# Later splits and epilogues in the product loops of a three-block transformer kernel, and the memory output made in pairs of units

## The edit

Four things are changed. Units whose inner dimension is shorter than 2048 (`mem_out`, `br_rwkv`, `br_mla`, `mla_*`) get the later place of the epilogue that `wide` products have. Products with that place and with a split, driven by `all_units`, run unit j-1's split between quarters 2 and 3 of unit j. Block 1's `gate2a` becomes the product beside the memory attention, and `mem_q` goes ahead of `mem_k` and `mem_v`; `gate2b` is cut into four single units, each followed by two units of `mem_out`. The residual of block 1 is loaded right after the attention's last output.

```diff
-        add("gate2a", 4); add("mem_k", 2); add("mem_v", 2); add("mem_q", 2); add("gate2b", 4); add("mem_z", 2)
-        add("mem_out", 8, 4); add("w_out", 8)
+        add("mem_q", 2); add("mem_k", 2); add("mem_v", 2); add("gate2a", 4); add("mem_z", 2)
+        for c in range(4):
+            add(f"gate2b{c}", 1); add(f"mem_out{c}", 2, 4)
+        add("w_out", 8)
...
+        def unit_work(eng, quarter, g0, i2, j, epilogue, split, late, lagged):
             quarter(eng, at, g, 2)
+            if lagged and not (type(i2) is int and i2 + j == 0):
+                split(i2, j - 1)
             quarter(eng, at, g, 3)
...
             if late:
                 epilogue(i2, j)
-            split(i2, j)
+            if not lagged:
+                split(i2, j)
...
+            first = 1 if lagged and looped >= 4 else 0
+            for u in range(2 * first):
+                unit_work(eng, quarter, g0, 0, u, epilogue, split, late, lagged)
...
-                with eng.Fori(0, looped // 2, 1) as i:
+                with eng.Fori(first, looped // 2, 1) as i:
...
+            if lagged:
+                split(n - 1 - (n - 1) % 2, (n - 1) % 2)
...
+                s.late = wide or units[s.g0][2] < DC
+                s.lagged = s.late and (split is not None or feeds is not None)
...
-                if part == 3 and not s.wide:
+                if part == 3 and not s.late:
                     epilogue(eng, u - u % 2, u % 2)
...
-            products(G("gate2a", H, "sig", dst=Tm, bias=("b_gate", 32), wide=True),
-                     G("mem_k", MH, "copy", after=True, dst=MQ, wide=True), G("mem_v", MH, "copy", dst=MVn, natural=True),
-                     G("mem_q", H, "copy", dst=MQ, at=4, scale=float(128 ** -0.5), wide=True))
+            products(G("mem_q", H, "copy", dst=MQ, at=4, scale=float(128 ** -0.5), wide=True),
+                     G("mem_k", MH, "copy", after=True, dst=MQ, wide=True), G("mem_v", MH, "copy", dst=MVn, natural=True))
...
-                                        side=(G("gate2b", H, "sig", dst=Tm, at=8, bias=("b_gate", 40), wide=True),))
+                                        side=(G("gate2a", H, "sig", dst=Tm, bias=("b_gate", 32), wide=True),))
...
-                     G("mem_out", pair(8, 6, 8, 12), "mul_add", after=True, dst=Y, src=Tm, split=(arena_r[4], arena_r[2])),
+            by_pairs = [g for c in range(4) for g in (
+                G(f"gate2b{c}", H, "sig", dst=Tm, at=8 + 2 * c, bias=("b_gate", 40 + 2 * c), wide=True),
+                G(f"mem_out{c}", pair(8, 6, 8, 12), "mul_add", after="mem_z" if c == 0 else False, dst=Y, at=4 * c, src=Tm, split=(arena_r[4], arena_r[2]), groups=8 if c == 3 else None))]
...
-                     loads_after=(o_done, MEM_HEADS), dve_pre=lambda dve: dve.wait_ge(oc_done, MEM_HEADS))
+                     loads_after=(oc_done, MEM_HEADS), loads_at=0, dve_pre=lambda dve: dve.wait_ge(oc_done, MEM_HEADS))
```

More of the change, by code:

```diff
@@ L277, in rest_of_weights @@
             nc.vector.tensor_tensor(ring_lo[slot][:, part], ring[slot][:, part], w_hi[q % 2][:, 0:size].bitcast(F32), ALU.subtract).then_inc(lo_ready, 1)
-        def unit_work(eng, quarter, g0, i2, j, epilogue, split, late):
+        def unit_work(eng, quarter, g0, i2, j, epilogue, split, late, lagged):
             more = g0 + j + 1 + (i2 if type(i2) is int else 0) < len(units)
@@ L293, in unit_work, with all_units @@
                 epilogue(i2, j)
-            split(i2, j)
-        def all_units(eng, quarter, g0, n, epilogue, split, late=False):
+            if not lagged:
+                split(i2, j)
+        def all_units(eng, quarter, g0, n, epilogue, split, late=False, lagged=False):
             other = g0 + n >= len(units) or units[g0 + n][2:] != units[g0][2:]
             looped = n - 2 if other else n
+            first = 1 if lagged and looped >= 4 else 0
+            for u in range(2 * first):
+                unit_work(eng, quarter, g0, 0, u, epilogue, split, late, lagged)
             if looped >= 4:
                 assert n % 2 == 0
-                with eng.Fori(0, looped // 2, 1) as i:
+                with eng.Fori(first, looped // 2, 1) as i:
                     for j in range(2):
-                        unit_work(eng, quarter, g0, 2 * i, j, epilogue, split, late)
+                        unit_work(eng, quarter, g0, 2 * i, j, epilogue, split, late, lagged)
             else:
@@ L306, in all_units @@
             for u in range(looped, n):
-                unit_work(eng, quarter, g0, u - u % 2, u % 2, epilogue, split, late)
+                unit_work(eng, quarter, g0, u - u % 2, u % 2, epilogue, split, late, lagged)
+            if lagged:
+                split(n - 1 - (n - 1) % 2, (n - 1) % 2)
         def pe_body(pe, g0, rhs, natural, fresh=None, wide=False):
@@ L364, in build, with __init__ @@
         class Prod:
-            def __init__(s, name, rhs, kind, dst=None, src=None, bias=None, scale=1.0, natural=False, at=0, after=False, rows=P, step=2, split=None, needs_loads=False, sums=None, also=None, before=None, gain=None, feeds=None, wide=False):
+            def __init__(s, name, rhs, kind, dst=None, src=None, bias=None, scale=1.0, natural=False, at=0, after=False, rows=P, step=2, split=None, needs_loads=False, sums=None, also=None, before=None, gain=None, feeds=None, wide=False, groups=None):
                 s.g0 = st.unit
@@ L392, in __init__ @@
                     st.splits += s.n
-                    st.split_by[name] = st.split_by["last"] = (st.splits, s.n)
+                    st.split_by[name] = st.split_by["last"] = (st.splits, groups or s.n)
                 s.sums, s.sq0, s.added0 = sums, norm_base[0], st.added
@@ L456, in act @@
             def act(s, act):
-                all_units(act, round_weights, s.g0, s.n, lambda i2, j: s.act_epilogue(act, i2, j), lambda i2, j: s.act_split(act, i2, j), s.wide)
+                all_units(act, round_weights, s.g0, s.n, lambda i2, j: s.act_epilogue(act, i2, j), lambda i2, j: s.act_split(act, i2, j), s.late, s.lagged)
             def act_part(s, act, u, part):
@@ L473, in part @@
                     quarter(eng, 0, g + 1, part - 2)
-                if part == 3 and s.wide:
+                if part == 3 and s.late:
                     epilogue(eng, u - u % 2, u % 2)
@@ L611, in dve @@
                     dve.wait_ge(bank_free, s.g0 + 2)
-                all_units(dve, rest_of_weights, s.g0, s.n, lambda i2, j: s.dve_epilogue(dve, i2, j), lambda i2, j: s.dve_split(dve, i2, j), s.wide)
+                all_units(dve, rest_of_weights, s.g0, s.n, lambda i2, j: s.dve_epilogue(dve, i2, j), lambda i2, j: s.dve_split(dve, i2, j), s.late, s.lagged)
             def dve_epilogue(s, dve, i2, j):
@@ L647, in dve_finish @@
                         dve.wait_ge(quarters_done, 4 * i2 + (4 * (s.g0 + j) + 4))
-                    nc.vector.tensor_tensor(tmp2[slot][:, :, :], ps, s.src[:, bass.ds(2 * i2 + 2 * j, 2), :], ALU.mult).then_inc(dve_mid, 1)
+                    nc.vector.tensor_tensor(tmp2[slot][:, :, :], ps, s.src[:, bass.ds(2 * i2 + (2 * j + s.at), 2), :], ALU.mult).then_inc(dve_mid, 1)
                     dve.wait_ge(dve_mid, i2 + (s.mid0 + j + 1))
@@ L677, in build, with __init__ @@
         class Run:
-            def __init__(s, *args, dve_body=None, loads=(), pre=None, dve_pre=None, loads_after=None, sp_first=None, ahead=None):
+            def __init__(s, *args, dve_body=None, loads=(), pre=None, dve_pre=None, loads_after=None, loads_at=1, sp_first=None, ahead=None):
                 s.sp_first, s.ahead = sp_first, ahead
@@ L684, in __init__ @@
                 s.dve_body, s.loads, s.pre, s.dve_pre = dve_body, loads, pre, dve_pre
-                s.loads_after = loads_after
+                s.loads_after, s.loads_at = loads_after, loads_at
                 if loads:
@@ L689, in sp @@
             def sp(s, sp):
-                late = 1 if s.loads_after else 0
+                late = s.loads_at if s.loads_after else 0
                 if s.sp_first:
@@ L694, in sp @@
                     p.sp(sp)
-                if late:
+                if s.loads_after:
                     sp.wait_ge(*s.loads_after)
@@ L1429, in block_1 @@
             _, _, o_done, oc_done = attention(MEM_HEADS, mem_qk, lambda h, s: MVn[:, s, h * P:(h + 1) * P], lambda h: MQ[:, 8 + h, :], PB, PT,
-                                        side=(G("gate2b", H, "sig", dst=Tm, at=8, bias=("b_gate", 40), wide=True),))
+                                        side=(G("gate2a", H, "sig", dst=Tm, bias=("b_gate", 32), wide=True),))
             X = S[5]
-            ending = products(G("mem_z", H, "silu_mul", dst=MQ, at=8, split=(arena_r[8], arena_r[6])),
-                     G("mem_out", pair(8, 6, 8, 12), "mul_add", after=True, dst=Y, src=Tm, split=(arena_r[4], arena_r[2])),
+            by_pairs = [g for c in range(4) for g in (
+                G(f"gate2b{c}", H, "sig", dst=Tm, at=8 + 2 * c, bias=("b_gate", 40 + 2 * c), wide=True),
```

(13 more changed lines are left out.)

## The program it belongs to

```python
# block 1, the end
mk, mv = split(rmsnorm(mem) @ w_mem_kv); om = softmax(mq @ mk.T * 128**-0.5) @ mv   # 4 heads
y_mem = (om * silu(mz)) @ w_mem_out                     # over 512 channels
g = sigmoid(gate_pre + b_gate)                          # three gates of 2048
y = g[0] * y_conv + g[1] * y_gla + g[2] * y_mem
x = x + y @ w_out
# block 2, the end
x = x + merged @ w_out_2
x = x + square(relu(rms_norm(x, norm2_g) @ w_ff1)) @ w_ff2    # 2048 -> 8192 -> 2048
# block 3
q, kv = rms_norm(q_a) @ wq_b, rms_norm(kv_a) @ wkv_b    # over 512 channels
u_rwkv, u_mla = (...) @ w_br_rwkv, (...) @ w_br_mla     # over 1024 channels
x = x + rms_norm((gates of u_mla and u_rwkv) @ w_out_3)
```

## Where the time went without the edit

| what | before |
|---|---|
| median of three runs | 3879.88 us (3877.65 to 3880.57) |
| the profiled execution's own time | 3876.78 us |
| its span | 3875.0 us, granted clock 0.995 |
| TensorE busy | 3773.4 us (97%) |
| VectorE busy | 2632.0 us (68%) |
| ScalarE busy | 1859.8 us (48%) |
| chain that ended last | TensorE 81%, VectorE 10%, ScalarE 4%, issue 3%, DMA 1% |

### Profiler output for the unedited kernel

The page is one execution under the profiler, slowest core; times in us unless marked ns, Lnnn a source line. Parts: engine busy times, 40 slices in busy tenths (PEclk is TensorE's granted clock), DMA queues, the critical chain, the costliest instruction groups (busy, mean ns, idle before and its releaser), DMA issues.

```text
span 3875.0 us, 77117 instructions
## 1 busy us (share of the span) xinstructions
PE 3773.4 (97%) x31098; PEld 3479.3 (90%) x31098; DVE 2632.0 (68%) x3821; ACT 1859.8 (48%) x2436; POOL 0.2 (0%) x4
## 2 busy tenths in 40 slices
PE   8999999999998999999999999999999999999997
PEld 7999998999898889999988888888889899998896
DVE  6799866887745774677666656565766766666565
ACT  5444444445554544476355444444545433355643
POOL 0000000000000000000000000000000000000000
PEclk9999999999999999999999999999999999999999
DMA  5555544435554556444555555555564311134454
GB/s 202 174 182 184 182 145 165 153 120 207 185 182 144 196 177 235 168 163 164 185 185 186 176 188 177 185 175 190 172 226 157 124 57 47 46 121 145 162 188 138
DMA packets 99112, 634.96 MB, mean 164 GB/s; under 512 B 10864, under 2 KB 14320, under 8 KB 28720
## 3 DMA queue, kind: packets, MB, share of 16 engines
q1 hardware_dynamic: 98832, 631.00, 47.6%
HBM read 622.53 MB, written 8.42 MB: 163 GB/s over the span
## 4 chain that ended last, share of the span: by engine, by line
PE 81%; DVE 10%; ACT 4%; issue 3%; DMA 1%; DVEq 0%; ACTq 0%; SPq 0%
PE ps_gemm L334 25%; PE ps_gemm L345 25%; PE ps_gemm L347 12%; PE ps_gemm L331 6%; ACT w_hi L271 2%; DVE ring_r L277 2%; PE ps_gemm L2094 2%; PE ps_aux L2094 2%; DVE arena L1372 1%; PE ps_gemm L2053 1%; PE ps_aux L2053 1%; DVE dve_tmp L500 1%; DVE arena L1668 1%; PE ps_aux L1781 1%; PE ps_gemm L2042 1%
## 5 line engine op out<-in xcount | busy, mean ns | idle before, releaser
L277 DVE TENSOR_TENSOR ring_r<-ring,w_hi 128x1024 fp32r<-128x1024 f32 (+3 forms) x1260 | 1407.6, 1126 | 855.9 <-ACT w_hi L271 841.9
L271 ACT ACTIVATE w_hi<-ring 128x1024 fp32r<-128x1024 f32 (+3 forms) x1260 | 1220.6, 978 | 1175.1 <-PE ps_gemm L345 583.5
L345 PE MATMUL ps_gemm<-arena_r,w_hi 128*128 128x512 f32 x4992 | 1264.4, 395 | 30.1 <-ACT w_hi L271 19.6
L345 PEld LDWEIGHTS ps_gemm<-arena_r,w_hi 128*128 128x128 f32 x4992 | 900.7, 189 | 202.7 <-ACT w_hi L271 18.3
L334 PE MATMUL ps_gemm<-arena_r,w_hi 128*128 128x256 f32 (+2 forms) x6560 | 880.0, 285 | 9.9 <-ACT w_hi L271 8.7
L334 PEld LDWEIGHTS ps_gemm<-arena_r,w_hi 128*128 128x128 f32 (+2 forms) x6560 | 822.3, 190 | 21.6 <-ACT w_hi L271 14.9
L347 PEld LDWEIGHTS ps_gemm<-arena_r,ring_r 128*128 128x128 f32 x4992 | 681.6, 191 | 59.2 <-DVE ring_r L277 11.1
L347 PE MATMUL ps_gemm<-arena_r,ring_r 128*128 128x256 f32 x4992 | 699.2, 283 | 4.0 <-DVE ring_r L277 2.6
L334 PE MATMUL ps_gemm<-arena_r,ring_r 128*128 128x256 f32 (+1 forms) x3280 | 483.3, 285 | 22.1 <-DVE ring_r L277 21.7
L334 PEld LDWEIGHTS ps_gemm<-arena_r,ring_r 128*128 128x128 f32 (+1 forms) x3280 | 428.0, 191 | 33.6 <-DVE ring_r L277 32.0
L1372 DVE SCALAR_TENSOR_TENSOR arena<-arena,vecs (+15 forms) x480 | 192.3, 464 | 0.0
(11 more groups left out here) (361 smaller groups left out, 2620.8 us busy)
## 6 DMA issues: line engine op xcount, KB each, us to landing
ring<-in_ff SPq DMA_DIRECT2D x128, 1024.0 KB, 4.9
ring<-in_w_out SPq DMA_DIRECT2D x48, 1024.0 KB, 4.9
ring<-in_gate SPq DMA_DIRECT2D x32, 1024.0 KB, 5.0
ring<-in_conv_a SPq DMA_DIRECT2D x16, 1024.0 KB, 5.0
ring<-in_conv_b SPq DMA_DIRECT2D x16, 1024.0 KB, 5.0
ring<-in_gla_v SPq DMA_DIRECT2D x16, 1024.0 KB, 5.0
ring<-in_conv_z SPq DMA_DIRECT2D x16, 1024.0 KB, 5.1
ring<-in_conv_out SPq DMA_DIRECT2D x16, 1024.0 KB, 5.0
```

The lines of the kernel that those rows point to most:

```text
L271: nc.scalar.activation(w_hi[q % 2][:, 0:size], ring[slot][:, part], ACT.Copy).then_inc(hi_ready, 1)
L277: nc.vector.tensor_tensor(ring_lo[slot][:, part], ring[slot][:, part], w_hi[q % 2][:, 0:size].bitcast(F32), ALU.subtract).then_inc(lo_read ...
L345: mm = nc.tensor.matmul(halves, w, r_both[:, :, kk, :], start=q == 0 and k == 0, stop=False)
```

## Timing with the edit

The edit saved 1.2% of the run time.

| what | before | after |
|---|---|---|
| median of four runs each | 3879.28 us (3877.65 to 3880.57) | 3833.89 us (3830.41 to 3837.64) |
| ratio, 95% interval | | 0.9883 (0.9866 to 0.9901) |
| the profiled execution's own time | 3876.78 us | 3830.64 us |
| its span | 3875.0 us | 3828.8 us, granted clock 0.995 |

What follows compares the result with a forecast made beforehand. The prediction took TensorE to bound the kernel nearly everywhere, with gains only where it waits for ScalarE or VectorE. Its terms, 15 + 8 + 8 = 31 us, about 30 expected, gave 3850 us, within 3838 to 3864.

Steps and rivals of the forecast that it cites:

- the pairs of `mem_out`: Block 1's eight `mem_out` units: second unit's epilogue and split fall under the next gate unit, 40.5 to 32 us, 8 saved.
- `ff1`: Three looped feed-forward products: the lagged split brings them to `lead`'s pace, 96 to 91 us each, about 15 us saved.
- `br_mla`, the `w_out` products and the last `ff2`: These products show hardly any waits, so the prediction gave them nothing.
- The short `mla_*` units: Units every 3.59 us against 2.8 of matmuls: later epilogue saves 0.6 us in each of 12 to 15, 8 us.
- some stalls to return at the hand-overs: At the new hand-overs some stalls return, so about 30 us is expected of the 31 us sum.
- The way to a slower time: Quarter 3's rounding waits for VectorE; `ff1` gains nothing, 24 units lose 0.6 us each: about 3892 us; slower, chance 0.03.

## Review

### Why the prediction was wrong

The direction was right, the sum was 15 us short, and one of its three terms (the pairs of `mem_out`) was put down to the wrong part of the change. The main cause of the measured gain is the later split: with every split put back behind its own unit's epilogue, and the other parts of the change kept, the kernel took 3876.7 us, 0.9997 of the kernel before. A split has ScalarE wait for VectorE's epilogue and VectorE wait for ScalarE's high half, and what stands behind it in either program waits too: with the splits put back, ScalarE stood idle 2.37 us ahead of a split in `br_mla`, the rounding of the next unit's quarter 2 came only behind that split, and TensorE waited 0.88 us for it. The later split lets this rounding go first.

- **`ff1`, 15 us forecast.** The prediction took the hand-ordered `lead` as the pace that the looped products would reach. They reached it (units of 11.17 us instead of 11.96): 16.5 us.

- **`br_mla`, the `w_out` products and the last `ff2`, nothing forecast, because they "show hardly any waits". This is the step that failed:** they gave 14.1 us, nearly the whole shortfall. The step read waits from the matmul rows. In the kernel before, the waits of TensorE's matmuls over `w_out` (1262.4 to 1356 us) are this one line (us in total, times, longest):

```profile
PE ps_gemm L345 <- ACT w_hi L271: 0.2, 1, 0.2
```

and the waits of its weight loads for ScalarE and VectorE, over the same stretch, these:

```profile
PEld ps_gemm L347 <- DVE ring_r L277: 3.7, 7, 0.5
PEld ps_gemm L345 <- ACT w_hi L271: 1.1, 4, 0.4
```

  The weight loads show 4.8 us of waiting, and the product became 4.4 us shorter once the split was moved; in the last `ff2` they show 3.9 us, and it became 4.0 us shorter. The windows of `w_out`, the kernel before and then the changed one (stretch, us, then busy time of matmuls, weight loads, VectorE, ScalarE):

```profile
1262.40:1356.30 93.90, 92.89 (x513) 78.53 (x514) 66.83 (x89) 47.46 (x62) 0.00 (x0) 1.00 0.53 189
```

```profile
1255.60:1345.10 89.50, 89.50 (x515) 78.62 (x514) 67.39 (x89) 48.47 (x62) 0.00 (x0) 1.00 0.58 199
```

  The same matmuls were counted 92.89 us busy before and 89.50 after, so 3.4 of the 4.4 us sat inside the matmuls' own busy time, and the other 1.0 us in pauses of which the list of waits shows only 0.2; the weight loads' busy time is the same, 78.5 us, and only its share of the stretch rose, from 84% to 88%. The Trainium skill, in "Perfetto Trace Analysis", section "Tensor Engine Instruction (MATMUL, LD_WEIGHTS)", says that the profiler estimates the end of a TensorE instruction from its size rather than observing it. This trace agrees: a 512-wide matmul is on record with 395 ns before and 392 ns after on average, though the units became 0.6 us shorter. Eight of them in a row take 2.00 us, so their starts lie about 0.23 us apart and each record reaches some 0.16 us into the next (an estimate from these two numbers); a pause of that length between two matmuls shows as busy time. A second sign was in the trace of before, and needed no view of waits: from the second unit on, units of `w_out` took 11.74 to 12.03 us from start to start, those of `conv_out`, with as many matmuls, 11.17 from its third unit on.

- **The same step, tested.** With the split and squares of the three products that add to the residual alone put back, the kernel took 3846.6 us, and `w_out`, the last `ff2` and `w_out_2` took 94.2, 93.4 and 91.0 us again, as before. `w_out_2` loses least (0.2 us a unit against 0.6). It does not have the second pair of sums of squares, 0.87 us of VectorE a unit, that the other two have in front of the remainder, and in the kernel before its weight loads waited 1.1 us for ScalarE's rounding and not at all for the remainder. That fits, but no run took these sums out alone.

- **The short `mla_*` units, 8 us forecast, 6.6 measured.** Their units went from 3.6 to 2.9 us as forecast, and fifteen of the sixteen gave 9.8 us; with the earlier epilogue (and split) of all units with a short inner dimension put back, they were 3.6 us again and the kernel took 3847.5 us. Of this, 3.1 us were given back at the next product, `gate_mla`, whose first weights now land too late: TensorE's wait for them grew from 1.3 to 4.2 us, the last `mla_v` unit from 4.86 to 7.29 and the first `gate_mla` unit from 19.59 to 20.29. The prediction expected some stalls to return at the hand-overs and put 1 us to them in all.

- **The pairs of `mem_out`, 8 us forecast, 5.4 measured, and mostly not by the pairing.** The prediction put the gain down to hiding an epilogue and split under the next gate unit. With the memory stage in its old order and everything else changed, the kernel took 3833.9 us, the same time, and the eight units of `mem_out` 36.2 us in one block against 35.2 in pairs and 40.4 before. The late epilogue and split did it, together: a pair took 8.8 us with both, 9.2 with neither and 9.7 with the late epilogue alone. A pair still costs more than the estimated 8.0 us: the first unit takes 4.48 us where 4.3 was put, the second 4.33 where 3.7 was put.

- **The way to a slower time did not happen.** It had quarter 3's rounding wait for VectorE as quarter 2's had, with about 3892 us; its own terms, 14 us lost and nothing from `ff1` and the pairs, give 3894, or 3886 with the 8 us of `mla_*`, which it does not mention. In `w_out` of the changed kernel the split is ready when it is reached, and ScalarE's rounding behind it is released by TensorE (start and duration in us, engine, line, operation, count, idle time before and its releaser):

```profile
1292.43 0.91 ACT L539 ACTIVATE arena_r<-arena,small  x2
1293.24 0.62 ACT L543 ACTIVATE arena<-arena  x1
...
1294.02 1.06 ACT L273 ACTIVATE w_hi<-ring 128x1024 fp32r<-128x1024 f32 x1 [0.16 <-PE ps_gemm L355]
```

- **The two parts need each other in `br_mla`.** It took 50.3 us before, 49.7 with neither part, 54.6 with the late epilogue alone and 46.3 with both: with the late epilogue alone the split comes right behind the epilogue that it waits for, which is where the 2.37 us of idle ScalarE were read. So the two parts' effects do not add up: taking out the later split cost 42.8 us, taking out the short units' late epilogue (and split) 13.6, and the whole change gained 45. With the wide products' later split kept and the short units as before, the kernel was still 31 us faster than before.

### What to carry to other kernels

Where engines work in order, put what waits for a round trip between two engines (an epilogue and the split that follows it, both) behind the work that the bottleneck needs next, not in front of it; a product already ordered so gives the price of the others. Judge whether TensorE is held up by the starts of equal units and by the waits of the weight loads, not by the matmuls' busy time or idle time alone. If one stage is both rearranged and reordered inside, undo one of the two before crediting the other: here the rearrangement gave about 1 us of 5.4.

### What the runs showed of the hardware

The granted clock falls to its lower level (1.2 instead of 2.4 GHz) for short stretches, not the same ones in each execution, and moves products whose code is unchanged. Behind `conv_out`'s first unit TensorE runs 16 matmuls on 16 partitions for another product, then `conv_out`'s second unit. The kernel before and then the changed one (start, duration, engine, line, operation, count):

```profile
620.89 4.99 PE L1447 MATMUL ps_aux<-arena 16*128 16x256 f32 x16
625.81 3.78 PE L345 MATMUL ps_gemm<-arena_r,w_hi 128*128 128x512 f32 x8
```

```profile
622.70 3.71 PE L1460 MATMUL ps_aux<-arena 16*128 16x256 f32 x16
626.34 2.12 PE L355 MATMUL ps_gemm<-arena_r,w_hi 128*128 128x512 f32 x8
```

and their windows from 625 to 630 us (the number of TensorE's matmuls in the first brackets, the granted clock third from the end):

```profile
625.00:630.00 5.00, 5.00 (x14) 3.58 (x13) 0.00 (x0) 0.32 (x1) 0.00 (x0) 0.50 0.05 21
```

```profile
625.00:630.00 5.00, 5.00 (x27) 4.07 (x26) 1.10 (x3) 1.06 (x1) 0.00 (x0) 1.00 0.40 169
```

At half the clock the eight matmuls took 3.78 us instead of 2.12, and `conv_out` took 96.4 us in the one and 93.2 in the other. TensorE had done the same work ahead of this stretch in both, and what decided is not shown.

The lower clock also came with a long wait. In the changed kernel TensorE stood idle 4.2 us ahead of `gate_mla`, and this is the window behind it, part of it at the lower level:

```profile
3553.00:3557.00 4.00, 4.00 (x13) 3.29 (x14) 2.20 (x2) 3.97 (x5) 0.00 (x0) 0.57 0.96 406
```

The other three profiled kernels with a long wait there show the same; the kernel before and the one with the short units' epilogue put back do not. The first unit of `gate_mla` took 20.1 to 21.3 us in the four and 19.6 in the two.

Over whole executions the mean clock and the span went together: with all splits put back one kernel ran from 3865.3 us at a mean clock of 0.996 to 3879.7 at 0.992, and 0.4% of 3870 us is 15 us, about the 14.4 us that they lie apart. A single profiled execution can so lie 10 us from its kernel's median, and a ledger of two traces is to be read only where the code differs.
